# Head of a hybrid decoder kernel: small products set between unit products, and mLSTM's first step moved ahead of the last weight split

### What does this kernel compute?

```
hn = rms_norm(x, norm_g); proj = hn @ w_in
q,k,v = silu(causal_conv(proj_gdn)); q,k = l2_normalize(...)
o_gdn = silu(z) * rms_norm(gated_delta_rule(q, k, v, g, beta))       # 6 heads, chunks of 64
o_ml  = silu(z) * rms_norm(sigmoid(o) * mlstm(q, k, v, log_i, log_f)) # 6 heads, running maximum m
o_mem = silu(z) * softmax(xq @ mem_k.T / sqrt(128)) @ mem_v          # 4 heads, 256 memory tokens
out = rms_norm(x + concat(o_gdn, o_ml, o_mem) @ w_out, final_norm_g)
```

### What was edited?

The sums of squares alternate with unit products of the values (`first_value`), and so do the gate turns, 16 of them in all; the remaining first products of the values follow. The transposes of the maxima alternate with unit products too, they start at tick 120 in place of 108, and the calls behind them move: `values(0)` from tick 116 to 142, the second `table_sums` from 140 to 152. In the last head ACT does `m_first(5)` before the split of slot LATE + 3.

```diff
--- before.py
+++ after.py
@@ -1068,8 +1068,8 @@
                     split_hi(LATE + 1)
                     turned_hi(2)
                     split_hi(LATE + 2)
+                    m_first(h, ALL_UNITS)
                     split_hi(LATE + 3)
-                    m_first(h, ALL_UNITS)
                     turned_hi(3)
                     m_carried(h)
                     m_square(h)
@@ -1848,10 +1848,18 @@
                 if b == 0 and k == KT // 2:
                     pe.wait_ge(w_split, 2)
                 for half in range(2):
-                    for j in range(TERMS * k, TERMS * k + TERMS):
-                        mm = by_dims(ps[:, FIRST_BANKS[2 + 2 * b + half], :], *weights(1, b * P, P), *tokens(half * HALF, HALF), j)
-                    if k == KT - 1:
-                        mm.then_inc(S["unit_done"], 1)
+                    for term in range(TERMS):
+                        first_key(b, k, half, term)
+
+            def first_key(b, k, half, term):
+                mm = by_dims(ps[:, FIRST_BANKS[2 + 2 * b + half], :], *weights(1, b * P, P), *tokens(half * HALF, HALF),
+                             TERMS * k + term)
+                if k == KT - 1 and term == TERMS - 1:
+                    mm.then_inc(S["unit_done"], 1)
+
+            def first_value(n):
+                k, half, term = n // (2 * TERMS), n // TERMS % 2, n % TERMS
+                first_key(1, k, half, term)
 
             def rows_of(src):
                 for c in range(NC):
@@ -1874,19 +1882,24 @@
             for c in range(NC):
                 mm = pe.matmul(ps[:, 6, 2 * c:2 * c + 2], acc[:, c * P:(c + 1) * P], ones[:, 0:2], start=(c == 0),
                                stop=(c == NC - 1), skip_group_check=True)
-            mm.then_inc(S["x_ss"], 1)
+                if c == NC - 1:
+                    mm.then_inc(S["x_ss"], 1)
+                first_value(c)
             pe.wait_ge(S["unit_out"], 2)
             pe.wait_ge(S["consts"], 2)
             for c in range(NC):
                 mm = pe.matmul(ps[:, 1, c * GATES:(c + 1) * GATES], gz[:, c * P:(c + 1) * P], pick[:, :], start=(c == 0),
                                stop=(c == NC - 1), skip_group_check=True)
-            mm.then_inc(S["gate_turned"], 1)
-            first_keys(1, 0)
+                if c == NC - 1:
+                    mm.then_inc(S["gate_turned"], 1)
+                first_value(NC + c)
+            for n in range(2 * NC, 6 * TERMS):
+                first_value(n)
             for half in range(2):
                 pe.wait_ge(S["x_diag"], half + 1)
                 pe.matmul(ps[:, 6 + half, :], ones[:, :], r_diag[:, 4 * half:4 * half + 4, :].rearrange("p c t -> p (c t)"),
                           start=True, stop=True).then_inc(S["x_sent"], 1)
-            for k in range(1, KT):
+            for k in range(3, KT):
                 first_keys(1, k)
 
             def decays(h):
@@ -1954,21 +1967,23 @@
             project(done + 76)
             pe.wait_ge(S["gate_kept"], 1)
             rows_of(i_t)
-            project(done + 108)
+            project(done + 120)
             pe.wait_ge(S["gate_m"], 1)
             pe.wait_ge(S["gate_kept"], 2)
             for i, first in enumerate((1, 0)):
                 for c in range(NC):
                     at = i * NC * MH + c * MH
                     mm = pe.transpose(ps[:, 2, at:at + MH], m_rows[:, first + c * P:first + (c + 1) * P], ident[0:MH, 0:MH])
-            mm.then_inc(S["gate_back"], 1)
+                    if i and c == NC - 1:
+                        mm.then_inc(S["gate_back"], 1)
+                    project(done + 121 + i * NC + c)
             pe.wait_ge(S["x_diag"], 3)
             pe.wait_ge(S["g_fk"], 2)
             pe.matmul(ps[:, 6, 0:N_MEM], ones[:, :], m_diag[:, :, :].rearrange("p c t -> p (c t)"), start=True, stop=True)\
                 .then_inc(S["x_sent"], 1)
-            project(done + 116)
+            project(done + 142)
             values(0)
-            project(done + 140)
+            project(done + 152)
             pe.wait_ge(S["gate_tab"], 1)
             table_sums(GH)
             project(before(8)[0] + 14)
```

### What does the profiler show before the change?

One profiled execution on the slowest core, in us unless ns is written; L12 is line 12 of the kernel. 1 busy time (PEld: TensorE's weight loads), 2 busy tenths in 40 slices (PEclk: granted clock), 3 DMA queues, 4 the chain that ended last, 5 costly groups with the idle time before them and its releaser, 6 DMA issues.

```text
span 547.3 us, 11690 instructions; the slowest of 8 cores (540.0 to 547.3 us)
## 1 busy us (share of the span) xinstructions
PE 516.9 (94%) x4780; PEld 471.5 (86%) x4780; DVE 393.0 (72%) x967; ACT 318.0 (58%) x667; POOL 35.0 (6%) x58
## 2 busy tenths in 40 slices
PE   4999999999999998999999999999998999998895
PEld 2677989889998888998889988899987899997884
DVE  3989896487376895776565869657769757787784
ACT  4978974356395528734186662469442857574722
POOL 3011100000010001100010100001000101000001
PEclk9999989999999999999999999999999999999999
DMA  8962235606004342002220231400423300454701
GB/s 195 349 236 78 78 90 180 213 2 232 1 1 157 90 129 110 1 2 87 86 80 1 77 117 59 156 1 2 154 88 95 148 1 1 138 190 156 230 1 40
DMA packets 25574, 55.46 MB, mean 101 GB/s; under 512 B 13616, under 2 KB 18480, under 8 KB 20528
## 3 DMA queue, kind: packets, MB, share of 16 engines
q1 hardware_dynamic: 25376, 54.44, 30.6%
q10 hardware_dynamic: 144, 0.26, 0.1%
HBM read 53.39 MB, written 1.31 MB: 100 GB/s over the span
## 4 chain that ended last, share of the span: by engine, by line
PE 55%; DVE 17%; ACT 13%; DMA 8%; issue 5%; POOLq 0%; SPq 0%; POOL 0%; DVEq 0%
PE ps L1770 28%; PE ps L1764 10%; DVE w_lo L1140 3%; ACT w_hi L794 2%; ACT gu_hi L784 2%; DVE kc L1248 2%; DMA xn_raw<-in_w_out 2%; PE ps L2208 2%; DMA b_pairs<-cut 2%; PE ps L1785 2%; DMA w_raw<-in_w_in 2%; DMA w_raw<-in_w_mem_kv 1%; PE ps L2221 1%; PE ps L1839 1%; PE ps L1926 1%
## 5 line engine op out<-in xcount | busy, mean ns | idle before, releaser
L1770 PE MATMUL ps<-w_hi,xn 128*128 128x256 f32 x1024 | 211.8, 293 | 3.3 <-DVE w_lo L1140 1.8
L1770 PEld LDWEIGHTS ps<-w_hi,xn 128*128 128x128 f32 x1024 | 164.9, 190 | 5.5 <-DVE w_lo L1140 2.2
L1770 PE MATMUL ps<-w_lo,xn 128*128 128x256 f32 x512 | 148.3, 290 | 0.0
L1764 PE MATMUL ps<-xn,w_hi 128*128 128x512 f32 x384 | 122.0, 398 | 1.0 <-DVE w_lo L1140 1.0
L1140 DVE TENSOR_TENSOR w_lo<-w_raw,w_hi 128x512 fp32r<-128x512 f32 x156 | 101.6, 681 | 7.1 <-ACT w_hi L794 5.1
L1770 PEld LDWEIGHTS ps<-w_lo,xn 128*128 128x128 f32 x512 | 97.4, 190 | 0.4
L1764 PEld LDWEIGHTS ps<-xn,w_hi 128*128 128x128 f32 x384 | 71.5, 190 | 17.1 <-DVE w_lo L1140 1.9
L1764 PE MATMUL ps<-xn,w_lo 128*128 128x512 f32 x192 | 75.6, 394 | 0.0
L794 ACT ACTIVATE w_hi<-w_raw 128x2048 fp32r<-128x2048 f32 x38 | 72.1, 1915 | 4.3 <-DMA w_raw<-in_w_mem_kv 3.7
L1764 PEld LDWEIGHTS ps<-xn,w_lo 128*128 128x128 f32 x192 | 36.3, 189 | 7.5
L1700 DVE TENSOR_SCALAR zed<-ps,sm 128x128 f32<-128x128 f32 x48 | 16.8, 349 | 31.1 <-PE ps L2208 30.7
(11 more groups left out here) (356 smaller groups left out, 1019.1 us busy)
## 6 DMA issues: line engine op xcount, KB each, us to landing
w_raw<-in_w_in SPq DMA_DIRECT2D x30, 1024.0 KB, 6.0
w_raw<-in_w_mem_kv SPq DMA_DIRECT2D x4, 1024.0 KB, 10.7
w_raw<-in_w_out SPq DMA_DIRECT2D x4, 1024.0 KB, 6.6
xn_raw<-in_w_out SPq DMA_DIRECT2D x4, 1024.0 KB, 9.3
x_in<-in_xt SPq DMA_DIRECT2D x7, 512.0 KB, 11.7
w_raw<-in_w_in SPq DMA_DIRECT2D x2, 512.0 KB, 10.5
mem_raw<-in_mem_t SPq DMA_DIRECT2D x1, 1024.0 KB, 10.9
mem_tok<-in_mem SPq DMA_DIRECT2D x2, 512.0 KB, 18.0
```

What stands on the lines that cost most here:

```text
L1764: return pe.matmul(dst, (wh, wh, wl)[term][:, k, :], (xh, xl, xh)[term][:, k, :], start=(j == 0), stop=(j == UNIT - 1))
L1770: return pe.matmul(dst, (xh, xh, xl)[term][:, k, :], (wh, wl, wh)[term][:, k, :], start=(j == 0), stop=(j == UNIT - 1))
```

### How fast was the old version?

| | |
|---|---|
| median of three runs | 549.01 us |
| profiled execution, its own time | 549.04 us |
| its span (slowest core, 6) | 547.3 us |
| PE busy | 516.9 us (94%) |
| DVE busy | 393.0 us (72%) |
| ACT busy | 318.0 us (58%) |
| mean granted clock by core | 0.988 to 0.996 |

### What happened to the run time?

Run time went up by 2.8%.

The changed kernel takes 564.06 us (median), where the kernel before took 548.78 us in the same comparison: a ratio of 1.0282 with a 95% interval of 1.0251 to 1.0313. It is slower by 15 us, far outside the forecast range. The profiled execution took 564.5 us, with a span of 562.7 us on core 7; core 6, the slowest before, went from 547.3 to 560.4 us.

A forecast was written before the change was run, and what follows sets the result against it. Head bound by PE behind the maximum turns and a DVE and ACT chain before them; last head by DVE and ACT. Head +0.3 us and last head -0.8 sum to -0.5 us: 548.5 us, range 546.0 to 550.6.

The forecast's parts named there:

- Alternation costs about 0.5 us: Head: alternation saves no weight loads; a unit product behind a small one takes 0.2 us, not 0.12, +0.5 us in all.
- Alternation keeps PE working, so I expect full clock: Head, at the maximum turns: alternating with unit products keeps PE busy, so the clock of 0.60 there becomes full.
- 2.6 us removed: Head: twelve unit products fill PE's 1.02 us idle before the maximum turns; full clock behind saves about 1.6 us.
- A new wait of 2.0 us for ACT's copy: Head, tick 144: PE idles 2.0 us for a bank ACT frees only after new_values(0), as values(0) moved behind tick 142.
- the sentence on the other side: Strongest way to a slower result: the new 2 us idle lowers the clock for some 4 us, 2 us more, 550.5 us.
- the whole head +0.3: Head in all: -2.6 + 0.5 + 0.4 + 2.0 = +0.3 us.
- r_row is delayed by about 0.4 us: Head: the first two alternations delay the first r_row copy by about 0.4 us, shortening only what PE's later waits swallow.
- -0.8 us in the last head: Last head: m_first starts 0.9 us before the weights land, so DVE goes on about 0.8 us earlier: -0.8 us.

### Why was the prediction wrong?

The changed kernel took 564.06 us against 548.78, where 548.5 had been forecast. The main cause of the 15 us is the alternation of products over 48 rows (the gate turns) and over 6 rows (the turns of the maxima) with unit products over 128 rows. With those two sets put back into batches, and all else of the change kept, the kernel took 553.14 us: 10.9 us came back. With all the alternation kept but the small products widened to 128 rows by zeros, it took 556.27 us. The other 4 us stay with the new order of the calls.

- **"Alternation costs about 0.5 us": this is the step that failed first.** The prediction priced a switch by a 256-column product behind a small one (0.2 us, not 0.12), whatever its rows, and even by that price the sixteen turns of the maxima come to 16 x 0.08 = 1.3 us, not 0.5. The eight sums of squares, which have 128 rows, cost nothing: 0.45 us a pair, as apart. The gate turns have 48 rows and the maxima 6, which the rows of the profile say (`48*128`, `6*128`). A pair of a gate turn and a unit product took 0.76 us where apart the two cost 0.47, and a pair with a turn of the maxima 0.47 where they cost 0.19: 8 x 0.29 + 16 x 0.28 = 6.8 us at full clock, over thirteen times the 0.5 us. The weight load (PEld in the profile) is not hidden at such a switch: it starts no earlier than its own product, with 0.24 us of PEld idle ahead of it, and with 128 rows it starts beneath the product before. The Trainium skill's page "TensorEngine Tiling (Array Packing)", section Key Properties, states that changing the tiling mode "drains the TensorE"; the trace would agree if 48 and 6 rows run as other modes than 128, which no row names. What the run with widened products shows is that the rows decide: the gate pair fell to 0.46 us. The Trainium skill's page "TensorE: Matmul & The Clock Gate", section "Step-by-step: what each phase is for", says that a weight load is pulled ahead of running products where the row groups don't conflict, or where it goes to the background weight buffer. The trace shows a load for a sum of squares that starts at 33.67 us, beneath the product that started at 33.59, though both use all 128 rows; of the two reasons only the second fits that. The load for a gate turn, at 36.56 us, starts no earlier than its own product at 36.57, and no run here shows to which buffer either goes.

- **"Alternation keeps PE working, so I expect full clock": wrong, and the reverse.** PE's busy share was 100% from 38 to 48 us on core 7, and the clock was 0.51. In the stretch with the gate turns it fell to half on every core, and took 3.8 us a core against 1.9 before (there on six of eight). In the stretch with the maxima, from 68 to 108 us, it took 5.3 us a core against 0.4 before: 3.6 of them from a fall that began while the turns alternated, 1.7 from one behind the new wait, each on all eight cores. With the gate turns over 128 rows the loss in the first stretch was 0.0 on all eight cores. As the kernel before and those with the gate turns in a batch lose 1.5 to 2.6 us there, the 48-row turns are suspect in a batch too; a batch over 128 rows was not tried. In the second stretch the loss with 128 rows stayed at 3.8 us.

- **"2.6 us removed": overstated.** That was the idle time ahead of the turns of the maxima (1.02 us) and the low clock behind them (0.60 from 71.0 to 75.3 us), both read on core 6, the slowest. The idle time was 0.2 to 1.0 us on the others, 0.6 in the mean, and only two of eight cores had the low clock there, 0.4 us in the mean: 1.0 us together, not 2.6.

- **"A new wait of 2.0 us for ACT's copy": right, in place and size.** This is the wait for a bank that ACT frees late, since the products that ACT's work ahead of that copy needs had moved back. It is 2.05 us in the changed kernel on core 6, 1.4 to 2.05 by core. What it sets off, a low clock that costs 2 us more, was left to the sentence on the other side: with every product in a batch but at the new places, the clock fell behind this wait on seven of eight cores, for 1.7 us each, and the kernel took 555.59 us; with the sums of squares alternated besides, on three of eight, and 553.14 us. So the order alone costs 4 to 6.5 us (553.14 against 548.90, 555.59 against 549.11), and the forecast gave the whole head +0.3.

- **"r_row is delayed by about 0.4 us": too small.** This is the first copy of x's norm, on ACT, ahead of the keys. On core 6 of the kernel before it stood in ACT's order behind a split that had waited for a DMA and ran until 40.6 us, which hides a delay of PE; on core 7 the copy waited 1.7 us for PE itself. With all in batches the keys' transposes start 2.1 us later in the mean, uncertain by about 1 us; in the changed kernel 5.3 us, as the gate pairs and the half clock stand ahead.

- **"-0.8 us in the last head": the mechanism ran, the gain did not come.** This is mLSTM's first step ahead of the last weight split. With this part alone the kernel took 549.53 us against 549.11, a ratio of 1.0004 (0.9988 to 1.0020). The 0.8 us was read on core 6, and there the turned outputs did come 0.8 us earlier relative to the head's start. On core 7, where the last weights had kept ACT waiting 0.6 us and not 2.9, they came 1.4 us later. PE's idle time in this place stayed at about 2 us in the mean (2.0 before, 2.1 after), and the clock fell behind it on five cores and not two.

Still open: how the 4 to 6.5 us of the order divide between the wait, the clock behind it and the late norm, which no run took apart. An estimate from the two traces, for all small products in batches at the new places: the turns of the memory heads' probabilities start 5.1 us later than before, of which 1.7 is more low clock (4.1 against 2.3 us up to there), 2.0 the wait, and 1.4 left for the late norm. Open too is why the clock falls while full-row turns of the maxima alternate (seven of eight cores) and not while full-row sums and gate turns do (none). The wait behind the turns is not the reason, as it began 4.7 us or more after the clock had fallen. The unit products there have 256 columns and not 512, and there are sixteen pairs; neither was tried.

### What carries over to other kernels?

Before small products are set between large ones, compare their number of rows: in a batch a product over 6 or 48 rows is cheap (0.07 and 0.24 us here), but each one between products over 128 rows cost 0.28 us more, and the clock fell. Either keep them together, or pad them to 128 rows with zeros. Padding made the gate pairs free here, but not those of the maxima, which took 0.34 us against 0.19 apart. Read a clock, an idle time or a wait that a change is to remove on all cores, not on the slowest one alone: here the three gains forecast from core 6 were smaller, or losses, on the others. And ask of each call that is moved which in-order engine frees the next bank.

### What did the runs show of the hardware?

- TensorE's granted clock went to 1.2 GHz (0.51 from 38 to 48 us on core 7) while its row of busy time read 100%. What preceded was not idleness: PE had read as busy since 32 us, and the fall came behind three pairs of a 48-row and a 128-row product. The same order of products over 128 rows kept the full clock on all eight cores. Busy share is no sign of full clock.
- At such a switch the weight load does not run beneath the product before it: 0.76 against 0.46 us for the same two products with 48 or 128 rows.
- Behind one and the same wait of 2.0 to 2.1 us the clock fell on seven of eight cores in one kernel (0.66 from 79 to 84 us on core 6), on three of eight in another and on all eight in a third. Such a loss is not certain on a core, but the slowest of eight sets the time: where three had it, the slowest core (551.5 us, the others 544.4 to 547.6) was one of the three.
